# One hybrid encoder layer on one core: residual and norms with tokens on partitions, down and output projections with activations stationary

### Which function is being tuned?

```python
def rms_norm(x, g):
    y = x32 * lax.rsqrt(jnp.mean(x32 * x32, axis=-1, keepdims=True) + EPS)
    return y * g

def swiglu_half(x, pre_g, w_gate, w_up, w_down, post_g):
    h = rms_norm(x, pre_g)
    u = jax.nn.silu(h @ w_gate) * (h @ w_up)
    return x + 0.5 * rms_norm(u @ w_down, post_g)

def run_layer(x, pos, token_mix, ff1, mix, ff2):
    x = swiglu_half(x, *ff1)
    mo, proj = mixer_projections(rms_norm(x, mix_pre_g), ...)   # one input projection w_in
    h_m, attn, new_state = token_mix(proj)                      # mLSTM heads | latent attention
    merged = jnp.concatenate([h_m, attn], axis=-1)              # 512 + 512 features
    x = x + rms_norm(merged @ w_out, mix_post_g)
    x = swiglu_half(x, *ff2)
    return x, new_state
```

### Which lines change?

**Layout.** X becomes [128, 5, 1024]: four tiles of 128 prompt tokens and one of the 64 sample tokens, each token on a partition. It is loaded and stored without transposes. A norm's sum now runs along a partition: ACT's Square with accum_out. Gains are rows, laid out over all partitions by a DMA (g_post and g_pre, 512 KB each); for the first norm a product with ones does it. After the norm PE transposes the rows (turn_pe) and ACT and DVE write H_HI and H_LO, already normalised, so that copies without a factor replace the multiplications by RB.

**Down and output projection.** rows_pe takes the activations as the stationary operand (128 tokens; the sample's 64 high and 64 low parts together as one load) and streams 512 columns of the weights. The result has tokens on partitions. A block is now two feature tiles by one 512 wide half of the output; all blocks of the first half come first. The first half's results are copied, squared and multiplied by the gain while the second half is multiplied. The last three blocks (LATE) are done tile by tile, in the order 0, 1, 2, sample, 3, so that a tile's sums, update and transposes can begin before the next tile is finished.

```diff
+ORDER = (0, 1, 2, 4, 3)
+LATE = 3
+        def rows_product(b, t, tile, act_rows, bank, start, stop):
+            wh, wl = (w[:, b % NS, 4 * t:4 * t + 4, :].rearrange("p t c -> p (t c)") for w in (W_HI, W_LO))
+            c = tile * P
+            if tile == 4:
+                both = act_rows[:, SEQ:T + DEC]
+                order = ((wh, both), (wl, both))
+            else:
+                hi, lo = act_rows[:, c:c + P], act_rows[:, T + DEC + c:T + DEC + c + P]
+                order = ((wh, hi), (wl, hi), (wh, lo))
+            for i, (w, x) in enumerate(order):
+                last = nc.tensor.matmul(PS[:, bank, :], x, w, start=start and i == 0, stop=stop and i == len(order) - 1)
...
+            for i, tile in enumerate(ORDER):                 # rows_pe: the last LATE blocks
+                for r in range(n_half - n_late, n_half):
+                    b = b1 + n_half + r
+                    weights_ready(pe, b)
+                    for t in range(2):
+                        k = 2 * r + t
+                        last = rows_product(b, t, tile, act_rows(k), SECOND[e][i],
+                                            r == 0 and t == 0, r == n_half - 1 and t == 1)
...
+                if e < 2 and i >= 3:
+                    turn_pe(pe, e + 1, i - 3)
```

**Entry of a stage on half of the tokens.** enter_pe multiplies the first two blocks of the next stage on token columns 0 to 287 as soon as tiles 0, 1 and 2 are turned, and on columns 288 to 575 afterwards. At the end of a projection ACT and DVE run through a list written out by hand:

```diff
+        def enter_pe(pe, p, b0, bank, begin, extra=None):
+            for i in range(begin, 3):
+                turn_pe(pe, p, i)
+            side_pe(pe, p, b0, bank, 0)
+            turn_pe(pe, p, 3)
+            side_pe(pe, p, b0 + 1, bank + 2, 0)
+            turn_pe(pe, p, 4)
...
+            side_pe(pe, p, b0, bank, 1).then_inc(w_used, 1)
+            side_pe(pe, p, b0 + 1, bank + 2, 1).then_inc(w_used, 1)
+        def around_act(act, e, count, nxt):
...
+            split_hi(act, nxt)
+            stat(0)
+            stat(1)
+            x_stat_act(act, p, 0)
+            stat(2)
+            x_stat_act(act, p, 1)
+            stat(3)
+            high_act(act, p, 0)
+            x_stat_act(act, p, 2)
+            stat(4)
+            high_act(act, p, 1)
+            x_stat_act(act, p, 3)
+            high_act(act, p, 2)
+            x_stat_act(act, p, 4)
+            split_hi(act, nxt + 1)
+            high_act(act, p, 3)
+            high_act(act, p, 4)
+        def around_dve(dve, e, nxt):
...
+            split_lo(dve, nxt)
+            update_dve(dve, e, 0)
+            update_dve(dve, e, 1)
+            norm_dve(dve, p, 0)
+            update_dve(dve, e, 2)
+            norm_dve(dve, p, 1)
+            sample_sum_dve(dve, e)
+            update_dve(dve, e, 3)
+            low_dve(dve, p, 0)
+            norm_dve(dve, p, 2)
...
```

```diff
+        def first_half_gain_dve(dve, e):
+            p["ss0"].at_least(dve, 1)
+            dve.wait_ge(gpost_in[e], 16)
+            nc.vector.tensor_scalar(SS0[:], SS0[:], SCALE[e] / D, SCALE[e] * EPS, ALU.mult, ALU.add)
+            nc.vector.tensor_tensor(YH[:, 0:4], YH[:, 0:4], row.to_broadcast([P, 4, DH]), ALU.mult)
+            nc.vector.tensor_tensor(YH[0:DEC, 4], YH[0:DEC, 4], g.g_post[0:DEC, 0:DH], ALU.mult).then_inc(p["y0_g"].sem, 1)
...
+                for at_d, dst, src, done in gains:            # load_rows, on SP
+                    if d == at_d:
+                        sp.dma_start(dst, src.to_broadcast([P, D])).then_inc(done, 16)
```

```diff
         def load_wait(sp, b):
-            if b >= NRAW:
-                sp.wait_ge(w_lo, b - NRAW + 1)
+            if b >= NS:
+                sp.wait_ge(w_used, b - NS + 1)
```

More of the change, by code:

```diff
@@ L96, in arrived @@
 def arrived(b):
-    return 16 * sum(LOADS[c] for c in range(b % NRAW, b + 1, NRAW))
+    return 16 * sum(LOADS[c] for c in range(b % NS, b + 1, NS))
+ORDER = (0, 1, 2, 4, 3)
+ROWS = (P, P, P, P, DEC)
+LATE = 3
 def build(nc, a, rope_table, outs):
@@ new lines, in turn_pe @@
+        def turn_pe(pe, p, i):
+            tile = ORDER[i]
+            n = ROWS[tile]
+            s = pre[p]
+            s["ht"].at_least(pe, i + 1)
+            if p and i == 0:
+                post[p - 1]["y0_c"].at_least(pe, TT)
+            if p == 0 and i == 1:
+                pe.wait_ge(g0_c, 1)
+            for h in range(2):
+                idx = 2 * i + h
+                bank = TURN[p][idx]
+                if bank in TURN[p][:idx]:
+                    s["lo"].at_least(pe, max(j for j in range(idx) if TURN[p][j] == bank) + 1)
+                for q in range(4):
+                    k = 4 * h + q
+                    last = nc.tensor.transpose(PS[:, bank, q * P:q * P + n], near(p).ht[0:n, i % 2, k * P:(k + 1) * P],
+                                               IDENT[0:n, 0:n])
+                last.then_inc(s["hT"].sem, 1)
@@ L519, in ffn_pe, with before @@
-            down(0, first=True)
-            with pe.Fori(1, KD // 2) as i:
-                down(i)
-        def ffn_act(act, f, p, b0, post_gain):
-            b1 = b0 + NB_GU
-            def gate_up(i, last=False):
+            def before(d, i):
+                if d == 0:
+                    if i == 0:
+                        f["mul"].at_least(pe, JF - 1)
+                    if i == TT - 1:
+                        f["silu"].at_least(pe, JF)
+                if d < NDH and i == 0:
+                    f["u_lo"].at_least(pe, 2 * d + 2)
@@ L564, in ffn_act @@
-            down(0, first=True)
-            with act.Fori(1, KD // 2 - 1) as i:
-                down(i)
-            down(KD // 2 - 1, last=True)
-        def y_out(act, p, m, slot, bank, gain, first):
-            if not first:
-                act.wait_ge(p["acc"].sem, m - 1 + p["acc"].base)
-            nc.scalar.activation(halves(PAIR[:, slot]), pair(bank), ACT.Square).then_inc(p["y_sq"].sem, 1)
-            nc.scalar.activation(halves(Y[:, bass.ds(m, 1), :].rearrange("p a t -> p (a t)")), pair(bank), ACT.Copy,
-                                 scale=GCOLS[:, bass.ds(m + GROW[gain], 1)]).then_inc(p["y_copy"].sem, 1)
+            b1 = b0 + NB_GU
@@ L1732, in build, with out_dve @@
+        def out_dve(dve, e):
+            for d in range(2, 6):
+                split_lo(dve, B_OUT + d)
+            first_half_sample_dve(dve, e)
+            split_lo(dve, B_OUT + 6)
+            first_half_gain_dve(dve, e)
+            split_lo(dve, B_OUT + 7)
+            around_dve(dve, e, FF2_0)
         block = ctx.enter_context(nc.Block())
```

908 lines of the change are left out of this document (458 added, 450 removed).

### What did one profiled run look like?

One profiled execution on the slowest core, in us unless ns is written; L12 is line 12 of the kernel. 1 busy time (PEld: TensorE's weight loads), 2 busy tenths in 40 slices (PEclk: granted clock), 3 DMA queues, 4 the chain that ended last, 5 costly groups with the idle time before them and its releaser, 6 DMA issues.

```text
span 1324.1 us, 22215 instructions
## 1 busy us (share of the span) xinstructions
PE 1282.1 (97%) x9238; PEld 1228.8 (93%) x9238; DVE 511.1 (39%) x716; ACT 406.6 (31%) x630; POOL 148.0 (11%) x158
## 2 busy tenths in 40 slices
PE   7999999999999899999998999999999999999996
PEld 6999999999999899999975679989999999999995
DVE  4443444433212253544247462254434444322123
ACT  4322222222222242332266343342222222222222
POOL 2000000000011131434025001140000000001111
PEclk9999999999999999999999699989999999999998
DMA  6223222222232402232300101302232222222312
GB/s 186 64 80 90 84 79 79 79 73 72 78 87 78 103 22 76 65 86 68 92 10 18 31 1 39 89 12 86 82 90 81 79 79 79 69 76 81 87 53 72
DMA packets 188273, 94.61 MB, mean 71 GB/s; under 512 B 17403, under 2 KB 187728, under 8 KB 188224
## 3 DMA queue, kind: packets, MB, share of 16 engines
q1 hardware_dynamic: 187120, 92.06, 24.8%
q0 software_dynamic: 1088, 1.84, 0.4%
q10 hardware_dynamic: 16, 0.00, 0.0%
HBM read 90.34 MB, written 3.55 MB: 71 GB/s over the span
## 4 chain that ended last, share of the span: by engine, by line
PE 94%; DVE 3%; DMA 1%; ACT 1%; issue 1%; SPq 0%; POOL 0%; POOLq 0%; ACTq 0%; DVEq 0%
PE PS L339 81%; PE PS L357 3%; PE PS L1593 2%; PE PS L1564 2%; PE PS L1579 1%; PE PS L371 1%; PE PS L1287 1%; DMA XIN<-in_x_prompt 1%; PE PS L942 1%; DVE Y L399 0%; PE PS L1275 0%; DVE DW L1434 0%; PE PS L1268 0%; POOL X L412 0%; DVE X L402 0%
## 5 line engine op out<-in xcount | busy, mean ns | idle before, releaser
L339 PE MATMUL PS<-H_HI,W_HI 128*128 128x288 f32 (+1 forms) x1760 | 381.2, 298 | 8.2 <-DVE H_LO L457 8.0
L319 ACT ACTIVATE W_HI<-RAW 128x1024 fp32r<-128x1024 f32 (+2 forms) x187 | 180.5, 965 | 670.2 <-PE PS L339 670.2
L339 PE MATMUL PS<-H_LO,W_HI 128*128 128x288 f32 (+1 forms) x1760 | 378.1, 296 | 0.0
L339 PE MATMUL PS<-H_HI,W_LO 128*128 128x288 f32 (+1 forms) x1760 | 377.9, 296 | 0.0
L323 DVE TENSOR_TENSOR W_LO<-RAW,W_HI 128x1024 fp32r<-128x1024 f32 (+2 forms) x187 | 208.8, 1117 | 290.2 <-ACT W_HI L319 290.2
L339 PEld LDWEIGHTS PS<-H_HI,W_HI 128*128 128x128 f32 (+1 forms) x1760 | 283.6, 189 | 10.1 <-issue 9.2
L339 PEld LDWEIGHTS PS<-H_HI,W_LO 128*128 128x128 f32 (+1 forms) x1760 | 284.3, 189 | 0.0
L339 PEld LDWEIGHTS PS<-H_LO,W_HI 128*128 128x128 f32 (+1 forms) x1760 | 284.2, 189 | 0.0
L339 PE MATMUL PS<-U_HI,W_HI 128*128 128x288 f32 x704 | 150.8, 296 | 0.0
L339 PE MATMUL PS<-U_LO,W_HI 128*128 128x288 f32 x704 | 150.7, 296 | 0.0
L339 PE MATMUL PS<-U_HI,W_LO 128*128 128x288 f32 x704 | 150.7, 296 | 0.0
(11 more groups left out here) (311 smaller groups left out, 1104.6 us busy)
## 6 DMA issues: line engine op xcount, KB each, us to landing
RAW<-in_ff_w_gate SPq DMA_DIRECT2D x44, 512.0 KB, 3.8
RAW<-in_ff_w_up SPq DMA_DIRECT2D x44, 512.0 KB, 3.8
RAW<-in_ff_w_down SPq DMA_DIRECT2D x32, 384.0 KB, 3.4
RAW<-in_w_in SPq DMA_DIRECT2D x21, 512.0 KB, 3.8
RAW<-in_ff_w_down SPq DMA_DIRECT2D x32, 320.0 KB, 3.2
RAW<-in_w_out SPq DMA_DIRECT2D x8, 512.0 KB, 3.9
XIN<-in_x_prompt SPq DMA_DIRECT2D x4, 512.0 KB, 6.9
out<-XIN SPq DMA_DIRECT2D x4, 512.0 KB, 3.0
```

What stands on the lines that cost most here:

```text
L319: nc.scalar.activation(W_HI[:, b % NW, 0:n, :], raw_slot(b)[:, 0:n, :], ACT.Copy).then_inc(w_hi, 1)
L339: last = nc.tensor.matmul(PS[0:m, bank + s, 0:n], w, x[:, s * n:(s + 1) * n], start=start and i == 0, stop=stop and i == 2)
```

### How long did it take before?

| what | us |
|---|---|
| median of three runs | 1323.2 (1323.05 to 1330.87) |
| span of the profiled execution | 1324.1 |
| TensorE busy in it | 1282.1 (97%) |
| DVE, ACT, POOL busy | 511.1, 406.6, 148.0 |

### What happened to the run time?

Change in run time: -2.5%.

The changed kernel takes 1290.95 us (median of four executions, 1286.48 to 1294.90), the kernel before, run beside it, 1323.51. The ratio is 0.9749, with a 95% interval of 0.9713 to 0.9785. The forecast was 1293, with a range of 1279 to 1310.

What follows compares the result with a forecast made beforehand. TensorE, busy 97% of the span, was taken as the bound. Terms -2.1 -0.6 +10.0 +1.2 -10.1 -10.1 -4.0 -15.1 = -30.8 against 1324.1 us gave 1293, range 1279 to 1310 (forecast's own 1287 to 1300, chance 0.60).

Steps and rivals of the forecast that it cites:

- The cadence: Down and output projections: 512-column products 226.7 ns apart, load hidden; -2.1 us for both downs, -0.6 for output.
- The stall at block 15: Second half of each down projection: PE waits 3.7 us because g_post lands late, 1.3 more for clock; +10.0 in all.
- The rival without a stall: Down projections: g_post arrives in time, so no stall at block 15; time 1283, chance 0.15.
- that of a slow broadcast: Down projections: g_post's row, read by 128 partitions, lands some 16 us later than 5.5; time 1325, chance 0.08.
- The stall in the output projection: Output projection: sums of squares and gain end at 10.3 us, low parts wanted at 9.1; +1.2 us.
- The entries: From a projection to 96 products of the next stage, into mixer and second FFN: -10.1 us each.
- half clock through the entries: Rival for all three entries: products run at half clock, +33 us at worst, typically half, 1310; chance 0.17.
- The start: Kernel's start to its 96th product: 39.9 us instead of 43.9, first product at 21.9; -4.0 us.
- The end: Last product to the end: 7.8 us instead of 23.0, with 3.9 on ACT and DVE; -15.1 us.
- Small edits at nothing: Copies for multiplications, low parts in two pieces, one selection matrix gone: all beside PE's products, 0 us.

Runs made afterwards that it cites:

- the second profile: Profile of a second run of the changed kernel, nothing altered: median 1288.67 us, ratio 0.9703, span of the profiled execution 1290.7 us.
- the first profile: Profile of the changed kernel's own first run: median 1290.95 us, ratio 0.9749, span of the profiled execution 1284.5 us.

### Why was the prediction right?

**The cadence** held: 226.8 ns by the chain of the changed kernel, 139.67 us for an undisturbed down projection against 139.6.

**The stall at block 15** was the right mechanism a little too small. The row landed 6.1 us behind block 13 in the first FFN and 4.9 in the second, where 5.5 was taken; PE waited 4.0 and 2.8 us (3.7 taken). The clock cost more than the 1.3 us of the forecast: in the first FFN block 15 began 4.2 us late, and blocks 15 to 18, 112 products, took 27.2 us instead of 25.4, so 1.8. Together 6.0 us, not 5.0; in the second FFN 5.9, and 5.0 in the second profile. The two runs with the row moved show that it is this row. The rival without a stall and that of a slow broadcast (5.7 and 4.5 us from issue to landing, not 20) are out.

**The stall in the output projection** (+1.2) failed. Its low parts were there 8.7 us behind the first half, before the 9.1 at which PE asks for them: the five squares with their sums took 3.2 us in all, not 4.5: one began every 0.61 us, each before the sum ahead of it was read out. Counted to the end of its pure products, the stage moved by -0.3 us; +0.6 was forecast.

**The entries** went by their working. Counted from the end of block 18: row 0 normalised at 13.1 (13.3 forecast), row 1 at 17.1 (17.3), row 2 at 23.0 (23.9), first product at 27.9 (30.2), 96th product at 45.3 (47.3); in FFN 2 46.3, without a cache (forecast 46.3). Gains of 12.1 and 10.1 us against 10.1 each, and 10.9 and 11.2 in the second profile. (The forecast says that 27 us of sums and spreads leave PE; the trace of the kernel before has 17 per entry. No term of the sum uses the 27.) That the size hangs on ACT and DVE is shown three ways: a later head start costs 6 to 9 us per entry, five additions on DVE 1 us, and a TensorE at full clock does not bring the first product nearer.

**The clock.** Its rival, half clock through the entries, did not come: the first 24 products ran low, for which 1.8 us were in the sum. But the clock is worth more than the forecast allowed in places that it didn't look at: some 3 us at the start, up to 10 in the mixer.

One reason that the forecast gives for this rival is misread: it says that 32 transposes at the start did not bring the clock up. Timeline of TensorE in the kernel before:

```profile
6.31 1.12 PE L696 MATMUL PS<-IDENT,XIN 64*128 64x64 f32 x8 [3.72 <-DMA XIN<-in_x_sample]
7.36 3.67 PE L705 MATMUL PS<-IDENT,XIN 128*128 128x128 f32 x16
11.26 1.58 PE L705 MATMUL PS<-IDENT,XIN 128*128 128x128 f32 x8 [0.23 <-DMA XIN<-in_x_prompt]
```

From 6.31 us on PE did nothing but transposes, with one wait of 0.23 us. By their start times those of 128 columns lie 0.21 us apart until 12.2 us and 0.11 behind it: the granted clock rose from 1.2 to 2.4 GHz among them. It fell again at 15.7 us, within the 3.3 us that PE waited for the last eight. So it is that wait, and not the transposes, behind which the pairs at 17.78 ran low. The Trainium skill, "TensorE: Matmul & The Clock Gate", Part 4, says that transposes do not count as work for the clock; this trace does not agree. The start of the changed kernel doesn't decide it: its three groups of eight transposes took 1.97 us each, but behind waits of 2.9 to 3.6 us, and the eleven products of ones ahead of the second group, which brought it to 1.10, filled those waits.

**The start** was too hopeful: -2.3 instead of -4.0. The chain per tile was right (5.53 us from one tile's transposes to the next, 5.6 forecast), but it began later, so that the first product came at 23.5, not 21.9. Its first step had a wait that the forecast leaves out, the first norm's gain laid out over the partitions by products with ones. Timeline of the changed kernel:

```profile
3.12 3.75 PE L830 MATMUL PS<-GROW,ONES 1*128 1x512 f32 x4 [3.12 <-DMA GROW<-in_ff_pre_g]
...
6.91 1.29 DVE L848 COPY G_PREa<-PS 128x512 f32<-128x512 f32 x2 [6.91 <-PE PS L830]
```

The tile had landed by 4.36 us, but its row was normalised only at 9.7, behind these copies; by the forecast's own terms (landing at 4.8, then 1.55 and 1.6) it would have been at 8.0.

**The end** was better by 1.2 us: the chain of ACT and DVE took 3.5 us instead of 3.9, and the run ended 3.0 us behind the store's issue, not 3.9. (The forecast's terms for that chain add up to 3.75, and 23.0 less 7.8 is 15.2.)

**Small edits at nothing** held. The 6.7 us in the mixer of the first profile are the clock's chance, as the second shows. The 1.3 us ahead of them are the other rhythm of one stage there (last section).

The errors lay on both sides: the gains of the first entry, the end and the output came out larger than forecast (some 4 us), that of the start smaller and the stalls larger (some 4). Most of the steps were the right ones; that their errors cancel so nearly is luck.

### What carries over to other kernels?

A norm that is turned from a matrix of ones into sums along the partition takes its work off TensorE, but puts DVE and ACT on the path; what counts then is how early they may begin, and finishing the last blocks tile by tile buys that. A small transfer that an in-order engine waits for belongs as far ahead as its space is free: two blocks sooner were worth 11 to 12 us here. Where TensorE must wait in short pieces, unread products in the gaps kept its clock here, and the times of the executions drew together.

### What had not been expected of the hardware

The 2016 paired products of a gate and up stage (two token halves per weight tile) take 268.8 or 262.1 us; with the 48 ahead of them the chain shows 275.43 or 268.71 for 2064. From the start times in the trace, the products lie 131, 131, 132 and 140 ns apart in the one case, 133.3 on the mean, and 132 and 128 (in one stage 131 and 129) in the other, 130.0 on the mean. Which it is shows with the first gap, 125 or 126 ns in all five stages of the fast kind and 130 or more in all others, and then holds for all 42 blocks; the slow pattern itself stands within the first 17 products. It is worth 6.7 us per stage, and 1.3 in the output gates' and values' stage (51.4 or 50.1 us). In the first nine profiles of the changed kernel and its variants, five of eighteen gate and up stages were the fast kind, in the kernel before neither. What decides it is open: a product more ahead of the pairs left all of them slow, which may be chance. So a change of up to 13 us between two executions of this code says nothing until its gate and up stages are compared.
